# First expert's rows by matmul with a one-hot, and spare matmuls in three waits of TensorE

**Trace summary.** The page is one execution under the profiler, slowest core; times in us unless marked ns, Lnnn a source line. Parts: engine busy times, 40 slices in busy tenths (PEclk is TensorE's granted clock), DMA queues, the critical chain, the costliest instruction groups (busy, mean ns, idle before and its releaser), DMA issues.

```text
span 515.0 us, 6953 instructions
## 1 busy us (share of the span) xinstructions
PE 444.1 (86%) x2150; PEld 335.4 (65%) x2150; DVE 342.4 (66%) x725; ACT 279.6 (54%) x550; POOL 105.3 (20%) x154
## 2 busy tenths in 40 slices
PE   2599999999999999999999915999999999998300
PEld 2476676776767667868778913777777777776200
DVE  4837484756575746748535783886986985986086
ACT  5524454545454568737603440875875875875142
POOL 3010000000000000012000005045545655553211
PEclk9999999999999999999999955999999999999655
DMA  7239221212121211000006565999999899710264
GB/s 285 74 109 369 69 81 41 81 41 81 41 81 41 81 42 41 1 1 1 1 1 244 195 255 179 421 418 422 370 384 393 345 379 389 281 42 20 101 261 163
DMA packets 17618, 87.90 MB, mean 171 GB/s; under 512 B 5696, under 2 KB 5824, under 8 KB 12864
## 3 DMA queue, kind: packets, MB, share of 16 engines
q1 hardware_dynamic: 12416, 79.27, 40.0%
q0 software_dynamic: 5184, 8.40, 4.5%
HBM read 85.56 MB, written 12.58 MB: 191 GB/s over the span
## 4 chain that ended last, share of the span: by engine, by line
PE 74%; DVE 10%; DMA 6%; issue 5%; ACT 4%; SPq 0%; POOLq 0%; DVEq 0%; ACTq 0%; POOL 0%
PE bank L518 23%; PE bank L769 5%; PE bank L774 4%; PE bank L775 3%; PE bank L776 3%; PE bank L543 3%; PE bank L641 3%; PE bank L796 3%; PE bank L642 3%; PE bank L643 3%; PE bank L554 3%; PE bank L754 3%; PE bank L564 3%; PE bank L800 3%; PE bank L798 3%
## 5 line engine op out<-in xcount | busy, mean ns | idle before, releaser
L888 ACT ACTIVATE attn<-attn,neg_max 128x128 f32<-128x128 f32 (+3 forms) x48 | 26.6, 557 | 53.8 <-DVE neg_max L1192 53.8
L518 PE MATMUL bank<-hT_high,w_qv_high 128*128 128x512 f32 x128 | 53.4, 417 | 1.9 <-DVE hT_low L1159 1.6
L518 PE MATMUL bank<-hT_low,w_qv_high 128*128 128x512 f32 x128 | 51.0, 398 | 0.0
L518 PE MATMUL bank<-hT_high,w_qv_low 128*128 128x512 f32 x128 | 50.9, 397 | 0.0
L1478 DVE TENSOR_TENSOR set_low<-set,gu_high 128x1024 fp32r<-128x1024 f32 x36 | 42.9, 1217 | 3.4 <-ACT gu_high L1032 1.4
L449 POOL TENSOR_SCALAR_AFFINE_SELECT wide<-wide 128x128 f32<-128x128 f32 x8 | 4.0, 515 | 187.4 <-ACT wide L959 187.4
L774 PE MATMUL bank<-gu_high,xT_high 128*128 128x512 f32 x96 | 39.4, 410 | 0.0
L1032 ACT ACTIVATE gu_high<-set 128x1024 fp32r<-128x1024 f32 x36 | 37.0, 1062 | 4.1 <-PE bank L776 2.4
L775 PE MATMUL bank<-gu_high,xT_low 128*128 128x512 f32 x96 | 37.7, 393 | 0.0
L474 POOL COPY scatter_at<-slot_to 128x1 int32 x16 | 17.6, 1100 | 77.4 <-DVE wide L1502 77.4
L1192 DVE CUSTOM_DVE_ANT_0 attn<-bank,attn 128x128 f32<-128x128 f32 (+3 forms) x48 | 21.9, 487 | 16.0 <-issue 15.4
(11 more groups left out here) (243 smaller groups left out, 1158.3 us busy)
## 6 DMA issues: line engine op xcount, KB each, us to landing
set<-w_expert SPq DMA_DIRECT2D x12, 2048.0 KB, 15.3
w_raw<-w_qkv SPq DMA_DIRECT2D x24, 512.0 KB, 3.5
set<-w_expert SPq DMA_DIRECT2D x12, 1024.0 KB, 16.6
attn<-w_expert SPq DMA_DIRECT2D x4, 2048.0 KB, 16.3
mixer_w<-w_out SPq DMA_DIRECT2D x1, 4096.0 KB, 14.3
attn<-w_expert SPq DMA_DIRECT2D x4, 1024.0 KB, 10.2
set<-y_dram SPq DMA_DIRECT2D x4, 1024.0 KB, 7.9
x_rows<-x SPq DMA_DIRECT2D x4, 512.0 KB, 5.6
```

The costliest lines, as they stand in the source:

```text
L518: mm = pe.matmul(dst[:, :], w_split[w][of_w][:, c, :], hT[of_h][:, c, :], start=(c + k == 0), stop=(c == KC - 1 and k == 2))
L888: act.activation(prob[:, u % 4, 0:w], prob[:, u % 4, 0:w], ACT.Exp, bias=neg_max[:, u:u + 1], scale=-1.0, accum_out=den[:, u:u + 1]).then_ ...
```

**Timings so far.**

| what | before |
|---|---|
| median of 3 runs | 515.86 us (515.54 to 516.2) |
| the profiled execution's own time | 516.72 us |
| its span in the trace | 515.0 us |
| TensorE matmul busy (PE) | 444.1 us, 86% |
| VectorE busy (DVE) | 342.4 us, 66% |
| ScalarE busy (ACT) | 279.6 us, 54% |
| GpSimd busy (POOL) | 105.3 us, 20% |
| mean granted TensorE clock | 0.939 |
| chain that ended last | PE 74%, DVE 10%, DMA 6%, issue 5%, ACT 4% |

**Computes.**

```python
def hierarchical_moe(h, w_gr, b_gr, w_er, b_er, w_gate, w_up, w_down):
    g_prob = jax.nn.softmax(hf @ w_gr + b_gr, axis=-1)
    g_w, g_idx = lax.top_k(g_prob, 1)                     # top-1 group
    e_logits = ...                                        # logits of that group's 4 experts
    e_val, e_idx = lax.top_k(e_logits, MOE_TOPK)          # top-2 experts
    e_w = jax.nn.softmax(e_val, axis=-1) * g_w
    ...
        act = jax.nn.silu(gate) * up * combine[...]
        y = y + jnp.einsum('bsef,efd->bsd', act, w_down[g])
    return y

def reference(x, ...):                                    # x: 512 tokens x 1024
    x = mixer_sublayer(x, ...)                            # norm, q/k/v, three kinds of attention, w_out
    x = x + hierarchical_moe(rms_norm(x, ln2_g), ...)     # 16 experts of 1024 -> 256 -> 1024
    return rms_norm(x, final_norm_g)
```

**Change tried.** Three things. The rows of expert 0 in its first turn are no longer gathered from DRAM and turned: VectorE builds `first_hot`, for each tile a 128x128 one-hot of token against slot, and TensorE multiplies `h2_rows` by it, in fp32, straight into the banks that held the turned rows, half before and half after the matmuls of the slot list. The gather of expert 0 falls away, and VectorE splits the weights of expert 0 in another order around its row split. Last, `spin` issues matmuls whose result nobody reads: 24, 4, 8 and 8 of 128 columns before the transpositions of the four tiles of the first norm, 8 before the first projection, 4 of 512 columns before the matmuls that count and rank the tokens, and 2 of 512 columns before the last down projection.

```diff
--- before.py
+++ after.py
@@ -49,6 +49,8 @@
 MIX_BANKS = [5 + m % 3 if m < 4 * TILES else 3 + m % 4 for m in range(6 * TILES)]
 
 K_CUT, Q_CUT = 3, 4
+START_SPINS, GAP_SPINS, END_SPINS = (24, 4, 8, 8), 4, 2
+FIRST_CUT = 4
 
 
 FILLS = [0, 6, 8, 11, 13, 4 * TILES]
@@ -154,9 +156,10 @@
         pad = sb("pad", [P, 2 * TILES, 8])
         top = sb("top", [P, 2 * TILES, 8])
         top_i = sb("top_i", [P, 2 * TILES, 8], U32)
-        iota = sb("iota", [P, P])
+        iota = sb("iota", [P, P + 1])
         pick = sb("pick", [P, TILES, GROUPS])
         scr = sb("scr", [P, TILES, EXPERTS])
+        first_rank = sb("first_rank", [P, TILES])
         rank_scr = sb("rank_scr", [P, TOPK, TILES, EXPERTS])
         chosen = sb("chosen", [P, TOPK, TILES, EXPERTS])
         member = sb("member", [P, TILES, EXPERTS], BF16)
@@ -226,6 +229,7 @@
         at[0] = 0
 
         slot_hot = part(front, TOPK * TILES * P // 2).bitcast(BF16).rearrange("p (n s) -> p n s", n=TOPK * TILES)
+        first_hot = front[:, 2 * D - TILES * P:2 * D].rearrange("p (t s) -> p t s", t=TILES)
         place_hot, place_low, place_high = (part(front, TOPK * TILES * COLS // 2).bitcast(BF16)
                                             .rearrange("p (n s) -> p n s", n=TOPK * TILES) for _ in range(3))
         y_pairs = [set0[:, 0:2 * D], set0[:, 2 * D:4 * D], set1[:, 0:2 * D], set1[:, 2 * D:4 * D]]
@@ -262,6 +266,7 @@
         turned2, h2T_ready, routed, wr_ready = sem("turned2"), sem("h2T_ready"), sem("routed"), sem("wr_ready")
         gate_in, gate_out = sem("gate_in"), sem("gate_out")
         member_ready, ranked, counted = sem("member_ready"), sem("ranked"), sem("counted")
+        first_hot_ready = sem("first_hot_ready")
         hot_ready, slots_done, slots_ready, turns_ready = sem("hot_ready"), sem("slots_done"), sem("slots_ready"), sem("turns_ready")
         gathered = [sem(f"gathered{b}") for b in range(SETS)]
         scattered = [sem(f"scattered{b}") for b in range(SETS)]
@@ -423,7 +428,7 @@
             pool.iota(dist_i, pattern=[[-1, SEQ]], base=SEQ - P, channel_multiplier=1).then_inc(iota_ready, 1)
             pool.iota(neg_dist, pattern=[[1, SEQ]], base=P - SEQ, channel_multiplier=-1,
                       allow_small_or_imprecise_dtypes=True).then_inc(iota_ready, 1)
-            pool.iota(iota[:, :], pattern=[[1, P]], base=0, channel_multiplier=0,
+            pool.iota(iota[:, :], pattern=[[1, P + 1]], base=0, channel_multiplier=0,
                       allow_small_or_imprecise_dtypes=True).then_inc(iota_ready, 1)
             pool.iota(token_low[:, :, :], pattern=[[1, TOPK], [0, TILES]], base=1, channel_multiplier=TOPK,
                       allow_small_or_imprecise_dtypes=True).then_inc(iota_ready, 1)
@@ -478,7 +483,7 @@
                                         bounds_check=last_row, oob_is_err=False).then_inc(scattered[b], 16)
 
 
-            for b in range(SETS):
+            for b in range(1, SETS):
                 gather(0, b)
             with pool.Fori(0, turns) as it:
                 own.enter(it, 2 * SETS)
@@ -496,8 +501,14 @@
 
         @block.tensor
         def _(pe):
+            def spin(times, into, moving):
+
+                for _ in range(times):
+                    pe.matmul(into[:, 0:moving.shape[-1]], ident[:, :], moving, start=True, stop=True)
+
             pe.wait_ge(consts_ready, 1)
             for t in range(TILES):
+                spin(START_SPINS[t], O_BANK, ident[:, :])
                 pe.wait_ge(rows_ready, t + 1)
                 for half in range(2):
                     if t >= 2:
@@ -527,6 +538,7 @@
                     mm = pe.transpose(PV[:, j * P:(j + 1) * P], vT[:, j * P:(j + 1) * P], ident[:, :])
                 mm.then_inc(v_turned, 1)
 
+            spin(START_SPINS[2], O_BANK, ident[:, :])
             pe.wait_ge(hT_ready, 2 * TILES)
             project(0, 0, PQ, q_done)
             project(0, 1, PK, k_done)
@@ -723,6 +735,7 @@
             route(3)
 
 
+            spin(GAP_SPINS, bank[6], x_rows[:, 0, 0:512])
             pe.wait_ge(member_ready, 1)
             for t in range(TILES):
                 mm = pe.matmul(bank[4][0:1, 0:EXPERTS], ones_b[:, 0:1], member[:, t, :], start=(t == 0), stop=(t == TILES - 1))
@@ -734,6 +747,19 @@
             mm.then_inc(ranked, 1)
 
 
+            XT, GU, AT, Y = bank[0:2], bank[2:4], bank[4], bank[5:7]
+
+            def first_rows(lo, hi):
+
+                for c in range(lo, hi):
+                    for t in range(TILES):
+                        mm = pe.matmul(XT[c // 4][:, (c % 4) * P:(c % 4 + 1) * P], h2_rows[:, t, c * P:(c + 1) * P],
+                                       first_hot[:, t, :], start=(t == 0), stop=(t == TILES - 1))
+                return mm
+
+            pe.wait_ge(h2_ready, TILES)
+            pe.wait_ge(first_hot_ready, 1)
+            first_rows(0, FIRST_CUT)
             pe.wait_ge(hot_ready, 1)
             for n in range(TOPK * TILES):
                 if n == TILES:
@@ -742,12 +768,11 @@
                     mm = pe.matmul(bank[5][:, 0:COLS], slot_hot[:, n, :], place[:, n, :],
                                    start=(n == 0 and place is place_low), stop=(n == TOPK * TILES - 1 and place is place_high))
             mm.then_inc(slots_done, 1)
-
-
-            XT, GU, AT, Y = bank[0:2], bank[2:4], bank[4], bank[5:7]
+            first_rows(FIRST_CUT, KC).then_inc(xT_done, 1)
+
 
             def turn_rows(it, b):
-                pe.wait_ge(gathered[b], it * 16 + 16)
+                pe.wait_ge(gathered[b], it * 16 + (16 if b else 0))
                 for c in range(KC):
                     if c % 4 == 0 and not (isinstance(it, int) and it + b == 0):
                         pe.wait_ge(xT_ready[c // 4], it * SETS + b)
@@ -818,13 +843,13 @@
             pe.wait_ge(turns_ready, 1)
             turns = pe.value_load(turns_i[0:1, 0:1], min_val=EXPERT_TURNS, max_val=EXPERT_TURNS * SLOT_TURNS)
             last = pe.value_load(turns_i[0:1, 1:2], min_val=EXPERT_TURNS - 1, max_val=EXPERT_TURNS * SLOT_TURNS - 1)
-            turn_rows(0, 0)
             for b in range(SETS):
                 expert_step(0, b, first=(b == 0))
             with pe.Fori(1, turns) as it:
                 for b in range(SETS):
                     expert_step(it, b)
             turn_act(last, SETS - 1)
+            spin(END_SPINS, bank[7], x_rows[:, 0, 0:512])
             down(last, SETS - 1, end=True)
 
 
@@ -1428,6 +1453,10 @@
             dve.tensor_scalar(turns_i[:, 1:2], turns_i[:, 0:1], 1, None, ALU.subtract).then_inc(turns_ready, 1)
 
             dve.wait_ge(ranked, 1)
+            own.step(dve.scalar_tensor_tensor(out=first_rank[:, :], in0=bank[3][:, 0:TILES * EXPERTS].rearrange("p (t e) -> p t e", t=TILES)[:, :, 0],
+                                              scalar=1.0, in1=member[:, :, 0], op0=ALU.add, op1=ALU.mult))
+            dve.tensor_tensor(first_hot, iota[:, 1:P + 1].unsqueeze(1).to_broadcast([P, TILES, P]),
+                              first_rank[:, :].unsqueeze(2).to_broadcast([P, TILES, P]), ALU.is_equal).then_inc(first_hot_ready, 1)
             own.step(dve.tensor_tensor(rank_scr[:, :, :, :],
                                        bank[3][:, 0:TILES * EXPERTS].rearrange("p (t e) -> p t e", t=TILES).unsqueeze(1)
                                        .to_broadcast([P, TOPK, TILES, EXPERTS]), chosen[:, :, :, :], ALU.mult))
@@ -1519,9 +1548,10 @@
                 if b + 1 < SETS:
                     split_gu_low(it, b + 1, GU_SPLITS - 1)
 
-            for k in range(GU_SPLITS):
+            split_gu_low(0, 0, 0)
+            split_xT_low(0, 0)
+            for k in range(1, GU_SPLITS):
                 split_gu_low(0, 0, k)
-            split_xT_low(0, 0)
             for b in range(SETS):
                 expert_step(0, b, first=(b == 0))
             with dve.Fori(1, turns) as it:
```

**After the run.** Change in run time: -1.2%.

The changed kernel takes 509.66 us (median of 4 runs, 509.0 to 510.94) against 516.03 us of the kernel before in the same series. The ratio is 0.9876, with a 95% interval of 0.9853 to 0.9898: 6.4 us less. The profiled execution took 510.16 us, its span is 507.9 us against 515.0 us, and its mean granted TensorE clock is 0.965 against 0.939. The spans of the two profiled executions differ by 7.1 us, their own times (516.72 and 510.16 us) by 6.6 us.

The account below looks back on a forecast made before the run. The prediction took TensorE, at half rate after its waits, to bound the expert loop. It summed 2 us at the start, 4 us in routing and 1.6 us at the end to 7.6 us, so 508.3 us, range 504.5 to 512.5 us.

Parts of the forecast that it names:

- Start: 13 projection matmuls win 2.6 us: First norm's projection: 13 matmuls, slow until 28.8 us in the kernel before, each take 0.2 us less, 2.6 us won.
- Start: 1 us lost by late spare matmuls, 0.5 us won by faster transpositions: First norm: 24 spare matmuls end near 10.7 us against transposes begun at 9.19 us; transposes twice as fast.
- Routing: 4 us: From counting to the second expert: one-hot rows and faster matmuls let later matmuls begin at 318 us, not 321.7 us.
- The gap matmuls: Four spare matmuls ahead of counting, mostly cold, from 296.9 to near 302.9 us, delaying counting by 1.3 us.
- End: 1.6 us: Last down projection: two spare matmuls of 0.94 us fit the 2.00 us wait; its cold matmuls become fast, 1.6 us won.
- The loop keeps what it is given: Expert loop: gathers leave 2 us later but are one fewer; no wait named a weight load, so the gain stays.
- The forecast way to slower: Clock not lifted: start delayed 4 us, counting 2.8 us, one-hot matmuls 15 us; near 524 us, 0.06 for slower.

**Why the prediction was right.**

The main cause of the 6.4 us (516.03 to 509.66 us, ratio 0.9876) is the one-hot: with it and without a single spare matmul the kernel took 0.9911 of the time before (0.9883 to 0.9938), and the stretch from the last two tiles' routing matmuls to the second expert shrank from 33.9 to 28.8 us. With all the spare matmuls and no one-hot it took 0.9969 (0.9937 to 1.0002).

The forecast was 508.3 us, 7.6 us less, as the sum of 2 us at the start, 4 us in routing and 1.6 us at the end. The spans of the two profiled executions differ by 7.1 us, their own times by 6.6 and the medians by 6.4. The total came out near, but not every term did:

- **Start: 13 projection matmuls win 2.6 us.** The first 24 projection matmuls took 5.75 us and not 8.45, so 2.7 us. But 8.45 us was the longest of four profiled executions without spare matmuls in the first norm; the others had 8.12, 7.86 and 7.32 us, and all four with them 5.75 to 5.79. In the mean the gain is 2.2 us, and 2.1 us of it were left at the last routing matmuls: from the first projection matmul to there it was 269.3 us without these spare matmuls and 267.2 us with them. The term was read from one trace and is some 0.4 us too large.
- **Start: 1 us lost by late spare matmuls, 0.5 us won by faster transpositions.** This step failed in part. In the changed kernel the 24 spare matmuls ended at 10.75 us, as forecast (10.7), and the first transposition was 0.6 us late against the tile that it turns. Yet from the start of the first scaled tile to the first projection matmul it was 15.33 us before, in the changed kernel and without these spare matmuls. TensorE waits for VectorE at the later tiles (0.66 and 1.92 us at the second and third in the kernel before), and this wait took up the delay. It also left nothing of the faster transpositions, which took 1.04 us a tile and not 1.94. In three other kernels with these spare matmuls the transposition was 0.9, 1.1 and 1.5 us late, and 0.02, 0.28 and 0.62 us of it came through. So the loss is 0 to 0.6 us, and the forecast was wrong to let all of a delay of TensorE and a gain of its transpositions reach the projection. Gain and loss together give some 1.8 us for the 2 us forecast (an estimate from the means of four traces each: 2.06 less 0.23 us); the errors partly cancelled, and that the net term came out near is luck.
- **A later start that is not the edit's.** The first projection matmul was 0.8 us late in the changed kernel's profile because the gain row landed later (the first scaled tile began at 8.58 us, not 7.76). Three other kernels with the same spare matmuls have 7.50, 7.54 and 7.79 us.
- **Routing: 4 us.** It was 4.9 us in the trace. Counting came 10.46 us after the last two tiles' routing matmuls began and not 9.21, close to the delay of 1.3 us that was forecast. The one-hot cost VectorE 0.8 us (0.9 forecast), and its matmuls took 3.8 us each half. The first two gate-up matmuls took 1.95 us. The one-hot matmuls ended 0.5 us earlier after those routing matmuls than forecast, and some 0.3 us are matmuls at half clock behind the point where the forecast stopped counting. The 4.9 us is one draw as well: two more profiled executions with the same code in this stretch took 28.03 and 27.30 us for it against 28.96, so 5.8 and 6.6 us less than before.
- **What in routing does it.** From counting to the second expert the kernel before took 24.7 us. Three spare matmuls in its gather wait brought 21.9 us, the one-hot alone 20.4 us. So of the one-hot's 4.3 us, 2.8 us are the clock of the first expert, which one-hot matmuls lift as other matmuls would, and 1.5 us are rows that are there earlier.
- **The gap matmuls.** The forecast had them mostly at half clock and counting 1.3 us late. In four profiled executions with them they took 6.4, 5.4, 5.4 and 3.7 us and delayed counting by 1.4, 0.4, 0.4 and 0 us. The stretch from the routing matmuls to the second expert was 28.1 us in the mean of three with the one-hot and them, and 29.2 us in the mean of two with the one-hot and without them. By the medians (0.9876 with them, 0.9897, 0.9848 to 0.9945, without) no gain is shown.
- **The clock under the one-hot.** In the kernel with the one-hot and no spare matmul the first half of the one-hot matmuls took 6.18 us, after a wait of 4.76 us and a few short matmuls, and the second half 3.82 us. This agrees in kind with the Trainium skill, TensorE: Matmul & The Clock Gate, section "What's actually happening", which says that "the default state is throttled, and activity releases the throttle".
- **End: 1.6 us.** The trace shows 39.0 and 37.4 us from the last down projection to the end. But the term is not there in every run: without the two spare matmuls the 2.00 us wait was followed by the half clock in two profiled executions and by the full clock in two. The kernel without them measured a ratio of 0.9889 (0.9852 to 0.9927), which can't be told from the changed kernel's. In the mean the term is perhaps half as large, an estimate from these four.
- **The loop keeps what it is given.** It did in this pair: 149.72 and 149.88 us, without a wait for a gather or a weight load. In four other kernels it took 150.7 to 151.9 us, with waits of 0.5 to 1.9 us for a later gather. The two longest (1.4 and 1.9 us) are in kernels that kept the first gather, but the kernel before kept it too and had none. What causes them is open; each kernel has one profile.

The forecast way to slower needed spare matmuls that do not lift the clock. The gap matmuls lifted it within their 6.4 us, and nothing of that way was seen. Its 4 us at the start were too few even so: 24 matmuls of 0.47 us from 2.8 us would end at 14.1 us, 4.9 us behind the 9.19 us of the kernel before.

**What to carry to other kernels.**

A wait of TensorE ahead of dense work can cost twice, by its length and by the half clock behind it; here 2.8 of 4.3 us were the second part, so ask first what the matmuls behind the wait will run at. Replacing a DRAM round trip by matmuls paid both here, and the matmuls that did useful work lifted the clock as the spare ones did. Before pricing a faster or later TensorE in a stage, find the engine whose work sets that stage's rhythm and how much delay its waits can take up. Take a clock term read from one trace as one draw: here the same term came out between 0 and 1.6 us at the end and between 1.6 and 2.7 us at the start.

**What the runs showed of the hardware that was not expected.**

- The same wait of 2.00 us ahead of the same matmuls was followed by the half clock in two of four profiled executions. In one of them the first two matmuls still took 0.49 and 0.39 us and those from the fourth on 0.63. The windows of the kernel without the spare matmuls at the end (window, length, then busy us of PE, PEld, DVE, ACT, POOL, granted clock, DMA share, GB/s) show it falling after the work had begun again, and rising before it ended:

```profile
466.00:468.00 2.00, 0.00 (x1) 0.01 (x1) 1.77 (x3) 0.38 (x1) 0.25 (x2) 1.00 0.00 0
468.00:469.00 1.00, 1.00 (x4) 0.81 (x5) 0.00 (x0) 0.00 (x0) 0.66 (x2) 0.85 0.00 0
469.00:472.00 3.00, 3.00 (x9) 2.32 (x8) 0.00 (x0) 0.34 (x1) 1.90 (x4) 0.50 0.26 86
472.00:473.00 1.00, 0.59 (x3) 0.17 (x1) 0.37 (x1) 0.98 (x2) 0.00 (x0) 0.94 0.00 0
```

- The clock also fell under a TensorE that was busy all through. The last two tiles' routing matmuls have 20 columns each and follow one another without a gap. They took 3.65 us in five profiled executions, where the clock stayed full, and 4.30, 4.45 and 4.78 us in three, where it fell under them. What decides between the two is open. The windows of the kernel before and of the one without any spare matmul, in this order, show the same stretch with TensorE busy all through:

```profile
292.00:296.00 4.00, 4.00 (x34) 4.00 (x34) 2.41 (x9) 2.22 (x6) 0.00 (x0) 0.88 0.97 408
```

```profile
292.00:296.00 4.00, 4.00 (x38) 4.00 (x36) 2.40 (x10) 2.28 (x6) 0.00 (x0) 1.00 0.98 412
```

- In the first 28 us of the kernel before the granted clock is recorded as 1.00, but matmuls take 0.63 us and later 0.39 to 0.40. At the start the durations have to be read, not the clock's row.
